# Copies that join a turned chunk, moved from VectorE to ScalarE in a two-layer encoder trunk

## The chip, the cores and the metric

One core of one Trainium2 chip. The time is that of one execution on the device, in microseconds (us); shown are the median and the extremes of several runs, and one further execution was taken by the hardware profiler. Lower is better.

## The reference: what is computed

A trunk of two layers over a sequence of 256 frames with 1024 features, all in float32. Each layer is a half-step SwiGLU feed-forward block (FFN), a mixer (a causal convolution branch and latent attention, gated and merged) and a second half-step FFN:

```
def _swiglu(h, w_gate, w_up, w_down):
    return (jax.nn.silu(h @ w_gate) * (h @ w_up)) @ w_down
...
for l in range(DEPTH):                      # 2
    x = x + 0.5 * _swiglu(_rms_norm(x, ffn1_norm[l]), ...)
    h = _rms_norm(x, mix_norm[l])
    ...                                     # conv branch, attention branch, gates
    x = x + y @ w_out[l]
    x = x + 0.5 * _swiglu(_rms_norm(x, ffn2_norm[l]), ...)
```

The FFN's inner width is 2816. The change touches the four FFNs alone (two in each of two layers).

## The kernel before

**Products from halves.** Each float32 operand is split into a high half, rounded for TensorE (`whi`, `hThi`, `gThi`), and a low half, the remainder (`wlo`, `hTlo`, `gTlo`). A product is three matmuls: high by high, high by low and low by high (lines 829 to 831). ScalarE makes the high halves by a copy that rounds (weights: line 1344), VectorE the low halves by a subtraction (weights: line 1854; activations: line 1861).

**The FFN.** The inner width is cut into 11 chunks of 256 columns, c = 0 to 10; the frames into two tiles, t = 0 and 1. For a chunk, TensorE forms gate and up (`gate_up`), ScalarE applies silu to the gate (line 1443), VectorE multiplies the two, `mul(c, t)` (line 1963), and the result `gu` has to be turned, since the down product needs it with the inner width on the partitions. Chunks 4, 5 and 7, 8 are formed in pairs by a scheme of seven block products; their results lie in `kept` and join the same path. A down product of chunk c comes about two chunks later on TensorE, so that the turning can go on meanwhile.

**How chunks 0 to 9 are turned.** `split_planes(c, t)` on ScalarE (line 1497) separates the float32 words of `gu` into two planes of 16-bit halves (`planes`, in `qkT`). SP sends them through one DMA transpose, `plane_turn` (line 537), into `turned` (also in `qkT`). `join(c)` on VectorE (line 1978) puts the 16-bit halves together again as float32 words in `g_turned` (in `gates`). `round_joined(c)` on ScalarE (line 1505) makes `gThi`, `rest_joined(c)` on VectorE (line 1861) makes `gTlo`, and TensorE may run the down product of chunk c. There is one buffer of each kind, so SP sends chunk c only when chunk c - 1 is joined (semaphore `joined`), and a join waits until the low half of the chunk before has been taken (`glo`).

**Chunk 10** is turned by TensorE itself, tile by tile (line 1028), with `round_gu` and `rest_gu` behind it. The end of an FFN on TensorE is written out as

```
for t in range(TT):
    gate_up(c, t)
    down(c - 2, t)
    turn(c, t)
    down(c - 1, t)
    down(c, t, last=True)
```

with c = 10: gate and up of chunk 10, down of chunk 8, the turn of chunk 10, down of chunk 9, down of chunk 10.

**Order.** Every engine has its own program, written out by hand, and runs it strictly in order; semaphores tie them together. SP's program loads the weights into a ring of three raw buffers (line 484) and has the transposes between the loads: at an FFN's end it is down weights of chunk 8, transpose of chunk 8, down weights of 9, transpose of 9, down weights of 10. Weights halves have a ring of six. GpSimd computes rotary angles and inverse roots and takes weight halves only in the mixer.

Of the kernel before, what the change touches and what calls it, by code (L numbers as in the profile page):

```python
# [18 lines left out]
ACT = mybir.ActivationFunctionType  # L19
# [5 lines left out]
U16 = mybir.dt.uint16  # L25
# [106 lines left out]
def unit_down(f, c):  # L132

    return UB[f] + AT[("D", c)]
# [36 lines left out]
def trunk(nc, a):  # L171
    with ExitStack() as ctx:
# [3 lines left out]
        def sem(name):  # L176
            return ctx.enter_context(nc.semaphore(name))
# [55 lines left out]
        g_turned = flat[:, 3072:3584]  # L233
# [3 lines left out]
        turned = qkT[:, 1, :].bitcast(U16).rearrange("p (j r) -> p j r", r=P)  # L237
# [56 lines left out]
        turned_landed = sem("turned_landed")  # L294
        joined = sem("joined")
# [4 lines left out]
        glo = sem("glo")  # L300
# [81 lines left out]
        def unit_released(eng, l, u):  # L382

            eng.wait_ge(unit_free, l * U_LAYER + u + (RING + 1))

        def raw_slot(l, u):
            return load_index(l, u) % RAW
# [4 lines left out]
        def raw_waits(eng, l, u):  # L392

            eng.wait_ge(raw_landed[raw_slot(l, u)], raw_count(l, u))

        def per_ffn(l, f, c, t):
            return l * (4 * NCH) + c * TT + (2 * NCH * f + t + 1)

        def per_gu(l, f, c, t):

            for b in BLK:
                if b <= c < b + 2:
                    return per_ffn(l, f, b, 0) + (1 if t == 0 else 3)
            return per_ffn(l, f, c, t)
# [7 lines left out]
        def per_turn(l, f, c):  # L412
            return (l * 2 + f) * (NCH - 1) + c + 1

        def per_norm(l, n, t):
            return l * (3 * TT) + (n * TT + t + 1)
# [19 lines left out]
        def gu_bank(c, t):  # L436

            return bank[:, (6 if c in UPPER else 4) + t, :]
# [901 lines left out]
        def _(act):  # L1340
            def rounded(l, u, src):

                act.wait_ge(unit_free, l * U_LAYER + u + 1)
                nc.scalar.activation(whi[:, slot(u, RING), 0:USED[u]], src, ACT.Copy).then_inc(whi_ready, 1)  # L1344

            def split(l, u):

                raw_waits(act, l, u)
                rounded(l, u, raw[:, raw_slot(l, u), 0:USED[u]])
# [83 lines left out]
            def ffn(l, f):  # L1433
                def silu(c, t):
                    if t == 0:
                        act.wait_ge(gu_done, per_plain(l, f, c))
                    else:
                        unit_released(act, l, unit_gu(f, c, 1))
                    if c:
                        act.wait_ge(gu_ready, per_gu(l, f, PLAIN[PLAIN.index(c) - 1], t))  # L1440
                    if isinstance(c, int) and c == 0:
                        act.wait_ge(rs_ready, per_norm(l, 2 * f, t))
                    nc.scalar.activation(sgate[:, t, :], gu_bank(c, t)[:, 0:FC], ACT.Silu,  # L1443
                                         scale=rs[:, t:t + 1]).then_inc(silu_ready, 1)
# [53 lines left out]

                def round_joined(c):

                    act.wait_ge(joined, per_turn(l, f, c) + 1)
                    if c >= 2:

                        unit_released(act, l, unit_down(f, c - 2))
                    nc.scalar.activation(gThi[:, (c % 2) * 2:(c % 2) * 2 + 2, :], g_turned.rearrange("p (k n) -> p k n", k=2),
                                         ACT.Copy).then_inc(ghi, 2)

                def round_gu(c, t):
                    act.wait_ge(gtr, (l * 2 + f) * TT + t + 1)
                    nc.scalar.activation(gThi[:, (c % 2) * 2:(c % 2) * 2 + 2, t * P:(t + 1) * P],  # L1510
                                         bank[:, 6 - 2 * t, 0:2 * P].rearrange("p (k n) -> p k n", k=2),
                                         ACT.Copy).then_inc(ghi, 1)
# [25 lines left out]
                down_split(0)  # L1538
                silu(1, 1)
                round_joined(0)  # L1540
                mixed_round()
                split_planes(1, 0)
# [76 lines left out]
                c = NCH - 1  # L1619
                final = (l, f) == (DEPTH - 1, 1)  # L1620
                after = (l, UB[f] + U_FFN) if f == 0 else (l + 1, 0)
                split(l, UB[f] + U_FFN - 1)
                silu(c, 0)
                round_joined(c - 1)
                round_gu(c, 0)
                if not final:
                    split(*after)
# [221 lines left out]
        def _(dve):  # L1849
            def remainder(l, u, src):  # L1850

                dve.wait_ge(whi_ready, l * U_LAYER + u + 1)
                n = USED[u]
                nc.vector.tensor_tensor(wlo[:, slot(u, RING), 0:n], src, whi[:, slot(u, RING), 0:n].bitcast(F32),  # L1854
                                        ALU.subtract).then_inc(wlo_ready, 1)

            def split(l, u):
                remainder(l, u, raw[:, raw_slot(l, u), 0:USED[u]])

            def rest(out, in_, hi):  # L1860
                return nc.vector.tensor_tensor(out, in_, hi.bitcast(F32), ALU.subtract)  # L1861
# [92 lines left out]
            def ffn(l, f):  # L1954
                def mul(c, t):
                    dve.wait_ge(silu_ready, per_gu(l, f, c, t))
                    if c:
                        before = PLAIN[PLAIN.index(c) - 1]
                        if before < NCH - 1:
                            dve.wait_ge(planes_ready, (per_turn(l, f, before) - 1) * TT + t + 1)  # L1960
                    if c == 0:
                        dve.wait_ge(rs_ready, per_norm(l, 2 * f, t))
                    nc.vector.scalar_tensor_tensor(out=gu[:, t, :], in0=gu_bank(c, t)[:, FC:2 * FC],  # L1963
                                                   scalar=rs[:, t:t + 1], in1=sgate[:, t, :], op0=ALU.mult,
                                                   op1=ALU.mult).then_inc(gu_ready, 1)
# [4 lines left out]
                    rest(gTlo[:, (c % 2) * 2:(c % 2) * 2 + 2, t * P:(t + 1) * P],  # L1970
                         bank[:, 6 - 2 * t, 0:2 * P].rearrange("p (k n) -> p k n", k=2), o).then_inc(glo, 1)

                def join(c):

                    dve.wait_ge(turned_landed, per_turn(l, f, c) * 16)
                    if c:
                        dve.wait_ge(glo, per_ffn(l, f, c - 1, 1))
                    nc.vector.tensor_copy(g_turned.bitcast(U16).rearrange("p (n b) -> p b n", b=2),  # L1978
                                          turned.rearrange("p (b j) r -> p b (j r)", b=2)).then_inc(joined, 1)

                def rest_joined(c):

                    dve.wait_ge(ghi, per_ffn(l, f, c, 1))
                    o = slice((c % 2) * 2, (c % 2) * 2 + 2)
                    rest(gTlo[:, o, :], g_turned.rearrange("p (k n) -> p k n", k=2), gThi[:, o, :]).then_inc(glo, 2)

                def gate_split(c, h):
                    split(l, unit_gu(f, c, h))

                def down_split(c):  # L1990
                    split(l, unit_down(f, c))
# [4 lines left out]
                def of_chain(c, name):  # L1996
                    remainder(l, unit_block(f, c, name), chain[1 if name == "T3" else 0])
# [24 lines left out]
                def add_T2(c):  # L2022
                    split_of(c, "T1")
                    add(c, "T2", lower_raw(c, "B22"))
# [80 lines left out]
                    mul(0, 1)  # L2105
                mixed_rows()
                gate_split(2, 1)
                join(0)
                down_split(0)
                mul(1, 0)  # L2110
                mul(1, 1)
# [1 line left out]
                mixed_rest()  # L2113
                gate_split(3, 0)
                mul(2, 0)
                join(1)
                gate_split(3, 1)
                down_split(1)
                of_chain(4, "B11")
# [2 lines left out]
                add_T1(4)  # L2122
                down_split(2)
                of_chain(4, "T1")
                join(2)
                add_T2(4)
                rest_joined(2)
                mul(3, 0)
# [4 lines left out]
                add_T4(4)  # L2133
                lower(4, "B21")
                of_chain(4, "T3")
                join(3)
                of_chain(4, "T4")
                up_first(4)
                down_split(3)
# [6 lines left out]
                block_mul(4, 1)  # L2146
                gate_split(6, 1)
                down_split(4)
                join(4)
                of_chain(7, "B11")  # L2150
                add_T1(7)
                rest_joined(4)
                down_split(5)
                mul(6, 0)
                mul(6, 1)
                join(5)
                of_chain(7, "T1")
                rest_joined(5)
                add_T2(7)
# [3 lines left out]
                add_T4(7)  # L2163
                lower(7, "B21")
                of_chain(7, "T3")
                join(6)
                of_chain(7, "T4")
                gate_first(7)
                down_split(6)
# [6 lines left out]
                block_mul(7, 1)  # L2176
                gate_split(9, 1)
                down_split(7)
                join(7)
                rest_joined(7)  # L2180
                gate_split(10, 0)
                mul(9, 0)
                mul(9, 1)
                join(8)
                gate_split(10, 1)
                rest_joined(8)
                down_split(8)
# [1 line left out]
                c = NCH - 1  # L2189
                final = (l, f) == (DEPTH - 1, 1)  # L2190
                after = (l, UB[f] + U_FFN) if f == 0 else (l + 1, 0)
                split(l, UB[f] + U_FFN - 1)
                mul(c, 0)
                join(c - 1)
                rest_joined(c - 1)
                rest_gu(c, 0)
                if not final:
                    split(*after)
# [242 lines left out]
            for l in range(DEPTH):  # L2441
# [32 lines left out]
                residual(l, 1, 1, 2, UM + U_MIX - 1)  # L2474
                rest_of(2, 1)
                ffn(l, 1)


# [39 lines left out]
```

## Time and profile before

| | us |
|---|---|
| median of 3 runs | 1038.76 |
| lowest, highest | 1037.18, 1040.77 |
| profiled execution, its own time | 1037.37 |
| its span, first to last instruction | 1035.6 |
| TensorE busy | 1022.3 (99% of the span) |
| VectorE busy | 845.9 (82%) |
| ScalarE busy | 661.2 (64%) |
| GpSimd busy | 332.9 (32%) |

How to read it: the busy time of an engine says how full it is, not whether it sets the time. For that the views needed are who waited for whom, and the timeline of single instructions around a wait. In a timeline row the first number is the start in us from the span's start, the second the duration; a bracket at the end gives the idle time of that engine before the row and what ended it. Matmul durations overlap each other. SPq is SP's queue, on which a row is the issue of a DMA; landing comes later.

### The profile page before, as it was taken

To read this page: it belongs to the slowest core of one execution; us is meant where nothing else is said; L and a number is where in the kernel's file an instruction comes from. 1 tells how busy PE (TensorE), PEld (TensorE's weight loads), DVE (VectorE), ACT (ScalarE), POOL (GpSimd) and SP (SyncE) were. 2 spreads that over 40 slices of the span, in tenths; PEclk is the share of its full clock that TensorE was granted. 3 is DMA by queue.
4 is the path that set the end of the run, shared out by engine and by line. 5 is a ranking of instruction groups with operands and counts; after the bars stand their busy time and mean duration, and the time that the engine had idled before them with its cause. 6 is when DMAs were issued, how large, how long until landed. Compare 5 with 4: busy or idle time off the path is not lost.

```text
span 1035.6 us, 13331 instructions
## 1 busy us (share of the span) xinstructions
PE 1022.3 (99%) x4905; PEld 855.1 (83%) x4905; DVE 845.9 (82%) x1008; ACT 661.2 (64%) x836; POOL 332.9 (32%) x258
## 2 busy tenths in 40 slices
PE   9999999999999999999999999999999999999998
PEld 6888887998888888888788888879988888888886
DVE  6998976798976898898589889756989688988972
ACT  6767665586874575667456666646778556656760
POOL 2999400148850100000049990002589300000000
PEclk9999999999999999999999999999999999999999
DMA  8968577555644596748659465875467365947481
GB/s 272 305 195 278 160 219 248 149 197 175 208 163 126 181 338 181 224 133 243 213 156 343 151 224 146 273 230 157 140 213 220 126 172 188 321 151 231 154 227 41
DMA packets 175185, 208.99 MB, mean 202 GB/s; under 512 B 64112, under 2 KB 129936, under 8 KB 175120
## 3 DMA queue, kind: packets, MB, share of 16 engines
q1 hardware_dynamic: 173904, 206.03, 63.8%
q10 hardware_dynamic: 1216, 2.11, 1.0%
q8 instruction: 39, 0.64, 0.3%
q14 instruction: 26, 0.21, 0.1%
HBM read 192.90 MB, written 1.05 MB: 187 GB/s over the span
## 4 chain that ended last, share of the span: by engine, by line
PE 90%; DMA 3%; DVE 3%; ACT 2%; issue 2%; SPq 0%; POOL 0%; DVEq 0%; ACTq 0%
PE bank L829 28%; PE bank L831 28%; PE bank L830 28%; DMA raw<-in_ffn_w_down 2%; DMA qkT<-qkT 1%; PE bank L966 1%; ACT whi L1344 1%; DVE wlo L1854 1%; PE bank L1128 1%; PE bank L1137 1%; PE bank L1158 1%; DVE gates L1978 0%; PE bank L868 0%; PE bank L836 0%; PE bank L1136 0%
## 5 line engine op out<-in xcount | busy, mean ns | idle before, releaser
L1854 DVE TENSOR_TENSOR wlo<-raw,whi 128x2048 fp32r<-128x2048 f32 (+2 forms) x136 | 309.0, 2284 | 29.6 <-ACT whi L1344 29.5
L1344 ACT ACTIVATE whi<-raw 128x2048 fp32r<-128x2048 f32 (+2 forms) x160 | 302.8, 1909 | 24.9 <-DMA raw<-in_ffn_w_down 16.9
L829 PE MATMUL bank<-whi,hThi 128*128 128x512 f32 (+1 forms) x816 | 316.1, 387 | 0.0
L831 PE MATMUL bank<-whi,hTlo 128*128 128x512 f32 (+1 forms) x816 | 311.4, 382 | 0.0
L830 PE MATMUL bank<-wlo,hThi 128*128 128x512 f32 (+1 forms) x816 | 311.3, 381 | 0.0
L697 POOL TENSOR_TENSOR small<-small,expo 128x1 f32<-128x1 f32 (+3 forms) x20 | 30.1, 1506 | 479.4 <-DVE small L1895 442.6
L831 PEld LDWEIGHTS bank<-whi,hTlo 128*128 128x128 f32 x816 | 153.2, 188 | 29.8
L829 PEld LDWEIGHTS bank<-whi,hThi 128*128 128x128 f32 x816 | 153.3, 188 | 28.6
L830 PEld LDWEIGHTS bank<-wlo,hThi 128*128 128x128 f32 x816 | 153.4, 188 | 28.3
L829 PE MATMUL bank<-whi,gThi 128*128 128x512 f32 (+1 forms) x416 | 163.0, 392 | 6.9 <-DVE gTlo L1861 6.9
L831 PE MATMUL bank<-whi,gTlo 128*128 128x512 f32 (+1 forms) x416 | 161.9, 389 | 0.0
L830 PE MATMUL bank<-wlo,gThi 128*128 128x512 f32 (+1 forms) x416 | 161.7, 389 | 0.0
L811 POOL TENSOR_TENSOR wlo<-raw,whi 128x2048 fp32r<-128x2048 f32 x24 | 110.1, 4607 | 21.7 <-ACT whi L1344 21.5
L2233 DVE SCALAR_TENSOR_TENSOR bank<-shared,vec,bank 128x256 f32<-128x256 f32 x240 | 98.1, 479 | 0.2
L829 PEld LDWEIGHTS bank<-whi,gThi 128*128 128x128 f32 x416 | 78.5, 189 | 23.5 <-DVE gTlo L1861 7.8
L831 PEld LDWEIGHTS bank<-whi,gTlo 128*128 128x128 f32 x416 | 78.4, 188 | 16.5
L830 PEld LDWEIGHTS bank<-wlo,gThi 128*128 128x128 f32 x416 | 78.6, 189 | 15.7
L1854 DVE TENSOR_TENSOR wlo<-htok,whi 128x2048 fp32r<-128x2048 f32 x32 | 73.2, 2287 | 10.1 <-ACT whi L1344 10.1
L715 POOL TENSOR_TENSOR small<-expo 128x1 f32<-128x1 f32 x72 | 74.2, 1030 | 5.9
L1344 ACT ACTIVATE whi<-htok 128x2048 fp32r<-128x2048 f32 x32 | 61.2, 1911 | 21.0 <-DVE htok L2002 17.2
L1497 ACT ACTIVATE qkT<-gates 128x512 uint16<-128x512 uint16 x80 | 48.6, 623 | 29.6 <-DVE gates L1963 15.7
L1443 ACT ACTIVATE gates<-bank,small 128x256 f32<-128x256 f32 x56 | 26.2, 468 | 50.5 <-PE bank L831 42.8
(201 smaller groups left out, 1355.1 us busy)
## 6 DMA issues: line engine op xcount, KB each, us to landing
raw<-in_ffn_w_down SPq DMA_DIRECT2D x88, 512.0 KB, 4.7
raw<-in_ffn_w_gate SPq DMA_DIRECT2D x68, 512.0 KB, 4.2
raw<-in_ffn_w_up SPq DMA_DIRECT2D x68, 512.0 KB, 5.2
raw<-in_w_in SPq DMA_DIRECT2D x48, 512.0 KB, 4.8
htok<-in_ffn_w_gate SPq DMA_DIRECT2D x16, 512.0 KB, 5.8
heads<-in_ffn_w_up SPq DMA_DIRECT2D x16, 512.0 KB, 6.8
raw<-in_w_out SPq DMA_DIRECT2D x16, 512.0 KB, 4.6
raw<-in_w_in SPq DMA_DIRECT2D x8, 544.0 KB, 5.3
```

Source lines behind the costliest of these rows:

```text
L697: return nc.gpsimd.tensor_tensor(out, in_, expo[:, :].to_broadcast([P, out.shape[-1]]), ALU.pow)
L715: nc.gpsimd.tensor_tensor(small[:, 95:96], expo[:, :], expo[:, :], ALU.mult)
L811: nc.gpsimd.tensor_tensor(wlo[:, slot(u, RING), 0:n], raw[:, raw_slot(l, u), 0:n], whi[:, slot(u, RING), 0:n].bitcast(F32), ALU.subtract). ...
L829: nc.tensor.matmul(out, lh, rh, start=start, stop=False, skip_group_check=skip)
L830: nc.tensor.matmul(out, lh, rl, start=False, stop=False, skip_group_check=skip)
L831: return nc.tensor.matmul(out, ll, rh, start=False, stop=stop, skip_group_check=skip)
L966: ins = nc.tensor.matmul(bank[:, 4 + t, :], left[:, 4 * h + k, t * P:(t + 1) * P], view(right, h, 2048, 4)[:, k, :], start=first and (h, k ...
L1344: nc.scalar.activation(whi[:, slot(u, RING), 0:USED[u]], src, ACT.Copy).then_inc(whi_ready, 1)
L1443: nc.scalar.activation(sgate[:, t, :], gu_bank(c, t)[:, 0:FC], ACT.Silu, scale=rs[:, t:t + 1]).then_inc(silu_ready, 1)
L1497: nc.scalar.activation(planes[:, :, :, t, :], words, ACT.Copy).then_inc(planes_ready, 1)
L1854: nc.vector.tensor_tensor(wlo[:, slot(u, RING), 0:n], src, whi[:, slot(u, RING), 0:n].bitcast(F32), ALU.subtract).then_inc(wlo_ready, 1)
L2233: ins = nc.vector.scalar_tensor_tensor(out=o, in0=i, scalar=w, in1=o, op0=ALU.mult, op1=ALU.add)
```

## The change

`join(c)` no longer exists on VectorE. The same copy, with the same two waits, is now the first part of `round_joined(c)` on ScalarE, so the join of every chunk stands directly ahead of its rounding. And at the end of an FFN two programs are reordered: on ScalarE `round_joined(9)` stands ahead of the rounding of the last down weights and of the silu of chunk 10, not behind both; on VectorE `rest_joined(9)` and `mul(10, 0)` stand ahead of the low half of those weights. SP's, TensorE's and GpSimd's programs are as they were.

```
 def round_joined(c):                                   # ScalarE
+    act.wait_ge(turned_landed, per_turn(l, f, c) * 16)
+    if c:
+        act.wait_ge(glo, per_ffn(l, f, c - 1, 1))
+    nc.scalar.activation(g_turned.bitcast(U16).rearrange("p (n b) -> p b n", b=2),
+                         turned.rearrange("p (b j) r -> p b (j r)", b=2), ACT.Copy).then_inc(joined, 1)
     act.wait_ge(joined, per_turn(l, f, c) + 1)
...
 c = NCH - 1                                            # ScalarE, end of an FFN
+round_joined(c - 1)
 split(l, UB[f] + U_FFN - 1)
 silu(c, 0)
-round_joined(c - 1)
 round_gu(c, 0)
...
-def join(c):                                           # VectorE
-    dve.wait_ge(turned_landed, per_turn(l, f, c) * 16)
-    if c:
-        dve.wait_ge(glo, per_ffn(l, f, c - 1, 1))
-    nc.vector.tensor_copy(g_turned.bitcast(U16).rearrange("p (n b) -> p b n", b=2),
-                          turned.rearrange("p (b j) r -> p b (j r)", b=2)).then_inc(joined, 1)
...
 c = NCH - 1                                            # VectorE, end of an FFN
+rest_joined(c - 1)
+mul(c, 0)
 split(l, UB[f] + U_FFN - 1)
-mul(c, 0)
-join(c - 1)
-rest_joined(c - 1)
 rest_gu(c, 0)
```

The nine other calls `join(0)` to `join(8)` are gone from VectorE's program; nothing else there moves.

How the rows stand on ScalarE at the end of the first FFN, before. The first row is the splitting of chunk 9 into planes, then the high half of the down weights of chunk 8, the rounding of chunk 8, the high halves of the down weights of 9 and 10, the silu of chunk 10, and the rounding of chunk 9:

```order
L1497 ACTIVATE qkT<-gates 128x4x128 x2
L1344 ACTIVATE whi<-raw 128x2048
L1505 ACTIVATE gThi<-gates 128x512
L1344 ACTIVATE whi<-raw 128x2048 x2
L1443 ACTIVATE gates<-bank,small 128x256
L1505 ACTIVATE gThi<-gates 128x512
L1510 ACTIVATE gThi<-bank 128x2x128
```

And with the change (the new join is L1504, the rounding L1510, chunk 10's rounding L1515):

```order
L1497 ACTIVATE qkT<-gates 128x4x128 x2
L1344 ACTIVATE whi<-raw 128x2048
L1504 ACTIVATE gates<-qkT 128x2x512
L1510 ACTIVATE gThi<-gates 128x512
L1344 ACTIVATE whi<-raw 128x2048
L1504 ACTIVATE gates<-qkT 128x2x512
L1510 ACTIVATE gThi<-gates 128x512
L1344 ACTIVATE whi<-raw 128x2048
L1443 ACTIVATE gates<-bank,small 128x256
L1515 ACTIVATE gThi<-bank 128x2x128
```

Chunk 9's rounding has moved up past the silu and one weight unit, and both roundings have their join in front.

VectorE at the same place, before. The first row is `mul(9, 0)` and `mul(9, 1)` around the low half of a gate unit, then chunk 8's join and low half, three weight units, and chunk 10's product ahead of chunk 9's join and low half:

```order
L1963 SCALAR_TENSOR_TENSOR gates<-bank,small,gates 128x256 x2
L1978 COPY gates<-qkT 128x2x512
L1854 TENSOR_TENSOR wlo<-raw,whi 128x2048
L1861 TENSOR_TENSOR gTlo<-gates,gThi 128x512
L1854 TENSOR_TENSOR wlo<-raw,whi 128x2048 x3
L1963 SCALAR_TENSOR_TENSOR gates<-bank,small,gates 128x256
L1978 COPY gates<-qkT 128x2x512
L1861 TENSOR_TENSOR gTlo<-gates,gThi 128x512
L1861 TENSOR_TENSOR gTlo<-bank,gThi 128x2x128
```

And with the change (weights L1859, low halves L1866, products L1968):

```order
L1968 SCALAR_TENSOR_TENSOR gates<-bank,small,gates 128x256 x2
L1859 TENSOR_TENSOR wlo<-raw,whi 128x2048
L1866 TENSOR_TENSOR gTlo<-gates,gThi 128x512
L1859 TENSOR_TENSOR wlo<-raw,whi 128x2048 x2
L1866 TENSOR_TENSOR gTlo<-gates,gThi 128x512
L1968 SCALAR_TENSOR_TENSOR gates<-bank,small,gates 128x256
L1859 TENSOR_TENSOR wlo<-raw,whi 128x2048
L1866 TENSOR_TENSOR gTlo<-bank,gThi 128x2x128
```

The two joins are gone, and the last weight unit has gone from ahead of chunk 10's product to behind it.

## Rows read from the trace of the kernel before

**Rows 1.** The page: busy time of the engines, and the granted clock in 40 slices.
```profile
PE 1022.3 (99%) x4905; PEld 855.1 (83%) x4905; DVE 845.9 (82%) x1008; ACT 661.2 (64%) x836; POOL 332.9 (32%) x258
...
PEclk9999999999999999999999999999999999999999
```

**Rows 2.** What TensorE waited for: us in total, times, longest us.
```profile
PE bank L829 <- DVE gTlo L1861: 6.9, 4, 1.7
...
PE bank L1028 <- DVE gates L1963: 0.9, 2, 0.6
```

**Rows 3.** Timeline of TensorE, end of the first FFN.
```profile
166.61 0.44 PE L1028 MATMUL bank<-ident,gates 128*128 128x128 f32 x2 [0.22 <-DVE gates L1963]
168.77 0.50 PE L829 MATMUL bank<-whi,gThi 128*128 128x512 f32 x1 [1.72 <-DVE gTlo L1861]
```

**Rows 4.** Timeline of SP's queue, same place: transpose of chunk 9, last down weights.
```profile
154.56 1.23 SPq L537 DMA_TRANSPOSE qkT<-qkT  x1
156.68 0.81 SPq L484 DMA_DIRECT2D raw<-in_ffn_w_down  x2
```

**Rows 5.** Landing of single transposes issued at 154.56, 486.73 and 990.35.
```profile
DMA to landing us min/median/max: 3.0/3.0/3.0
...
DMA to landing us min/median/max: 3.8/3.8/3.8
...
DMA to landing us min/median/max: 7.5/7.5/7.5
```

**Rows 6.** Timeline of VectorE, end of the first FFN.
```profile
163.87 2.29 DVE L1854 TENSOR_TENSOR wlo<-raw,whi 128x2048 fp32r<-128x2048 f32 x1 [1.86 <-ACT whi L1344]
166.08 0.48 DVE L1963 SCALAR_TENSOR_TENSOR gates<-bank,small,gates 128x256 f32<-128x256 f32 x1
166.47 0.73 DVE L1978 COPY gates<-qkT 128x1024 uint16<-128x1024 uint16 x1
```

**Rows 7.** Timeline of ScalarE, end of the first FFN.
```profile
156.20 0.61 ACT L1505 ACTIVATE gThi<-gates 128x512 fp32r<-128x512 f32 x1
...
161.92 1.92 ACT L1344 ACTIVATE whi<-raw 128x2048 fp32r<-128x2048 f32 x1 [3.30 <-DMA raw<-in_ffn_w_down]
163.74 0.45 ACT L1443 ACTIVATE gates<-bank,small 128x256 f32<-128x256 f32 x1
167.29 0.63 ACT L1505 ACTIVATE gThi<-gates 128x512 fp32r<-128x512 f32 x1 [3.09 <-issue]
```

**Rows 8.** Groups by line and shape: busy us, mean ns, idle before and releasers.
```profile
L1978 DVE COPY gates<-qkT 128x1024 uint16<-128x1024 uint16 x40 | 30.1, 753 | 2.8 <-DMA qkT<-qkT 2.6
...
L1505 ACT ACTIVATE gThi<-gates 128x512 fp32r<-128x512 f32 x40 | 25.0, 626 | 32.6 <-issue 18.2 <-DVE gates L1978 14.5
...
L1400 ACT ACTIVATE qkT<-x 128x1024 uint16<-128x1024 uint16 x3 | 3.2, 1058 | 10.6 <-DVE x L1950 10.6
```

**Rows 9.** Timeline around chunk 6 in the first FFN: rounding, low half, TensorE's use.
```profile
131.53 0.62 ACT L1505 ACTIVATE gThi<-gates 128x512 fp32r<-128x512 f32 x1
...
133.87 0.69 DVE L1861 TENSOR_TENSOR gTlo<-gates,gThi 128x512 fp32r<-128x512 f32 x1
...
136.31 0.39 PE L829 MATMUL bank<-whi,gThi 128*128 128x512 f32 x1
```

**Rows 10.** Timeline, end of the second FFN: rounding of chunk 8, last weights' load.
```profile
488.37 0.61 ACT L1505 ACTIVATE gThi<-gates 128x512 fp32r<-128x512 f32 x1
...
489.29 1.05 SPq L484 DMA_DIRECT2D raw<-in_ffn_w_down  x2
```

**Rows 11.** Timeline, end of the fourth FFN: transpose of chunk 8, and what follows.
```profile
990.35 1.52 SPq L537 DMA_TRANSPOSE qkT<-qkT  x1
...
997.97 1.15 ACT L1497 ACTIVATE qkT<-gates 128x512 uint16<-128x512 uint16 x2 [0.52 <-DVE gates L1963]
...
1000.84 0.61 ACT L1505 ACTIVATE gThi<-gates 128x512 fp32r<-128x512 f32 x1
...
1000.87 0.81 SPq L484 DMA_DIRECT2D raw<-in_ffn_w_down  x2
```

More of the change, by code:

```diff
@@ L2107, in ffn @@
                 gate_split(2, 1)
-                join(0)
                 down_split(0)
@@ L2115, in ffn @@
                 mul(2, 0)
-                join(1)
                 gate_split(3, 1)
@@ L2124, in ffn @@
                 of_chain(4, "T1")
-                join(2)
                 add_T2(4)
@@ L2135, in ffn @@
                 of_chain(4, "T3")
-                join(3)
                 of_chain(4, "T4")
@@ L2148, in ffn @@
                 down_split(4)
-                join(4)
                 of_chain(7, "B11")
@@ L2155, in ffn @@
                 mul(6, 1)
-                join(5)
                 of_chain(7, "T1")
@@ L2165, in ffn @@
                 of_chain(7, "T3")
-                join(6)
                 of_chain(7, "T4")
@@ L2178, in ffn @@
                 down_split(7)
-                join(7)
                 rest_joined(7)
@@ L2183, in ffn @@
                 mul(9, 1)
-                join(8)
                 gate_split(10, 1)
```

## The prediction

> **What bounds the kernel now.** The profiled execution took 1037.37 us, 1035.6 of it span, against a median of 1038.76 in the three timed runs; the sum below is made on the profiled one and then taken off the median. I read the page's busy shares first: TensorE is busy for 1022.3 us, 99%, and the granted clock stands in its top tenth in all 40 slices [rows 1]. So nothing that happens on the other engines counts unless it opens or closes a gap on TensorE. The next view is who TensorE waited for [rows 2]: one wait stands out, 6.9 us in 4 pieces of 1.7, for VectorE's low half of a turned chunk (`gTlo`), and beside it 0.9 us in 2 pieces for VectorE's product `gu`. Four pieces, four feed-forward blocks (FFN): the timeline at the end of the first FFN shows the place [rows 3]. TensorE turns tile 0 of chunk 10 at 166.61 for 0.44 us, then stands still for 1.72 us until chunk 9's low half is there at 168.77. The other three ends have the same 1.72.
>
> Why is it late? Chunk 9 had been sent to the DMA transpose at 154.56 [rows 4], and that transpose takes 3.0 us to land [rows 5], so it lay there from 157.6. But VectorE ran its join only at 166.47 [rows 6], because in its program order the low half of the last down weights (163.87 for 2.29) and `mul(10, 0)` (166.08) stand ahead; those weights reached ScalarE only at 161.92, after 3.30 us of waiting for their DMA [rows 7]. ScalarE rounds at 167.29, VectorE subtracts, TensorE goes on. The gap is thus about order, not about load.
>
> **The change part by part.**
>
> *The copy changes engine.* VectorE loses 40 copies of 753 ns, 30.1 us [rows 8]. ScalarE gains 40. The trace has no such join there; the nearest row is its own copy of 128x1024 uint16, 1058 ns [rows 8], which reads with stride 2 and writes dense, where the join does the reverse. Bounds: 0.75 us (the copy as VectorE does it) and 2.1 us (twice the row, if the half-word writes cost a cycle more each). I take 1.06. The Trainium skill speaks against this move: "ScalarE: Activation LUTs", Rules for kernel authors, gives plain elementwise work to VectorE because it is faster per element in 16-bit types. The rows agree as to the instruction: 0.305 us more for each copy. By that rule alone the sum would be 40 x 0.305 = 12.2 us slower; whether it is depends on who waits, which is a rival below.
>
> *The eight joins of chunks 0 to 7 in each FFN* I cost at nothing. ScalarE idled 32.6 us in front of its 40 roundings, 14.5 of it put down to the join it now does itself [rows 8], against 40 x 1.06 = 42.3 us added. What remains is absorbed where ScalarE next waits for TensorE. The cover at its thinnest is chunk 6: in the first FFN its rounding starts at 131.53, its low half ends at 133.87 + 0.69 = 134.56, and TensorE wants it at 136.31 [rows 9], 1.75 us later. Here the join goes in front of the rounding, which then ends at 131.53 + 1.06 + 0.07 + 0.62 = 133.28 (0.07 is the step between dependent instructions, as from 166.47 + 0.73 on VectorE to 167.29 on ScalarE, [rows 6, 7]): still before VectorE comes to the low half at 133.87. If this cover were gone, each such place would cost what the copy costs above 1.75 us, so nothing at 1.06.
>
> *The join of chunk 8* costs something, through a queue. SP may send chunk 9 to the transpose only when chunk 8 is joined. VectorE had done this by 154.5; now ScalarE does it where its rounding stood, at 156.20 [rows 7]: done at 157.26, so SP issues at 157.33 instead of 154.56. On SP the load of the last down weights is queued behind: 1.23 us of issue [rows 4] plus 0.04, so 158.60 instead of 156.68, 1.92 later. From that issue to ScalarE's pass over these weights took 161.92 - 156.68 = 5.24 us, hence 163.84. Second FFN: rounding at 488.37, load now at 488.37 + 1.13 + 1.27 = 490.77 instead of 489.29, 1.48 later [rows 10]. The third repeats the first, 1.9 later. Fourth: rounding at 1000.84, load at 1003.24 instead of 1000.87, 2.37 later [rows 11]; here ScalarE's split of chunk 9 at 997.97 had already waited for the landing of chunk 8, 7.5 us after its issue at 990.35 (the row names VectorE's product, which ended in the same tenth), [rows 5, 11], and that issue waits for chunk 7's join, about 1.0 later now; so the fourth may be 3.4 later.
>
> *The new order at the end.* On ScalarE chunk 9 is joined and rounded ahead of those weights: landed at 157.33 + 3.0 = 160.3, rounded by 160.3 + 1.06 + 0.07 + 0.63 + 0.07 = 162.1, before the weights are there at 163.84. On VectorE `mul(10, 0)` is ahead of the weights' low half. From the pass's start it takes 1.82 to the silu (161.92 to 163.74), 0.45 for the silu, 0.06 to hand over: 2.33, where it took 166.08 - 161.92 = 4.16. So 1.83 us is won back on the product, against 1.92, 1.48, 1.9 and 2.4 to 3.4 lost on the load. The product and with it TensorE's turn move by +0.09, -0.35, +0.07 and +0.5 to +1.6.
>
> *The low half of the last weights* moves behind the product: 166.17 + 0.48 + 2.2 = 168.9 with the small low half of chunk 10 ending at 169.3. TensorE wants both after turn and chunk 9, at 166.70 + 0.44 + 12 products of 0.227 = 169.9. Hidden, by 0.6 us.
>
> *The sum.* Chunk 9's low half is done by 163, so the 1.72 us gap behind the turn goes; the turn itself is late by the shifts above. Gains: 1.72 - 0.09 = 1.63; 1.72 + 0.35 = 2.07; 1.65; and 0.1 to 1.2, of which I take 0.7, since only part of a queue's delay should reach a landing that already has traffic ahead of it. Together **6.0 us**. 1037.37 - 6.0 = 1031.4 for the profiled one, 1038.76 - 6.0 = **1032.8 us** for the median. If the load were not delayed at all, the gaps and the 0.9 us of waits for the product would go: 7.8 us, the low bound, 1031.0.
>
> **The rivals.** A measurement of this kernel tells about 0.3%, 3.1 us, from no change.
>
> (a) *The last weights take the place of the chunk.* Same mechanism, larger price: if ScalarE's join costs 2.1 us, chunk 9's send and the load behind it are 1.05 later in each FFN, 2.1 in the fourth. The gain falls to 6.0 - 5.3 = 0.7: 1038.1, no change. At 1.3 us per join it would still be 4.8. For it: no row shows these half-word writes on ScalarE. Against: its rows follow the element count whatever the type (512 of f32 take 626 ns, 1024 of uint16 take 1058, [rows 8]).
>
> (b) *Slower: chunk 9 lands late, and ScalarE stands in front of it.* The join now precedes the weights and the silu in ScalarE's order, so a late landing holds up both. The chunk-9 landings took 3.0 to 3.8 us, but one of chunk 8 took 7.5 [rows 5]. With 7.5: landed 164.8, rounded 166.6, weights 166.5 to silu and product, turn at 169.4, chunk 9 at 169.8 instead of 168.77: 1.0 us lost. Likewise 0.6, 1.2 and 1.7 to 2.7 in the others, about 5 in all: 1043.8. It decides from a landing time of 6.4 us. Against it: chunk 9 is sent when the load before it, issued 5 us or more earlier, has landed, and the one after it comes behind.
>
> (c) *ScalarE was the wrong engine*, the mechanism behind the skill's rule: delays of the 40 copies add up instead of being absorbed, up to 40 x 0.305 - 6.0, 1045. It needs the waits for TensorE that resynchronise ScalarE to be shorter than 1 us; chunk 6's 1.75 us speaks against it.
>
> **How the numbers follow.** Forecast as worked out, with a gain of 4 to 7.8 us: 0.70. A middle case, in which a term is missed by up to 4 us (rival (a) in part or in full, or part of the eight joins): 0.18, of it 0.06 still with a gain above 3.1. Rival (b): 0.08. Rival (c): 0.04. So faster 0.76, same 0.12, slower 0.12. The low end is 7.8 us and a microsecond of scatter of the median, 1030.0; the high end takes in rival (a) nearly whole, 1037.5; what is left out is the rest of (a), (b) and (c).
>
> **What would show it.** In the new profile: ScalarE's join row near 1.06 us x40; TensorE's wait of 6.9 us for `gTlo` gone or below 1; its wait for `gu` in front of the turn up from 0.9 to perhaps 2; SP's transpose of chunk 9 about 2.8 us later and the load right behind it; ScalarE still waiting for that load after it has rounded chunk 9; VectorE's busy time down by 30. The prediction is wrong if TensorE's turn at an FFN's end comes more than 1 us later than before, or if a new wait of TensorE stands inside an FFN.

## The result and the profile after

The change took 1030.11 us (median of 4, 1028.5 to 1030.88) against 1039.05 us before (1037.18 to 1040.77) in the same comparison: ratio 0.9912, 95% interval 0.9891 to 0.9933, 8.9 us faster. Forecast were 6.0. Two later comparisons on two other occasions, with 15 runs of before each, gave 0.9942 (0.9929 to 0.9954) and 0.9949 (0.9935 to 0.9962): 6.3 and 5.8 us. The direction was right; how 6 and 9 go together is most of what follows.

The profiled execution after took 1028.5 us, its span 1026.6, 9.0 less than before. The busy shares and clock of the page, which answer to [rows 1]:

```profile
PE 1018.3 (99%) x4905; PEld 853.3 (83%) x4905; DVE 821.0 (80%) x968; ACT 714.2 (70%) x876; POOL 319.2 (31%) x258
...
PEclk9999999999999999999999999999999999999999
```

VectorE lost 40 instructions and 24.9 us of busy time (its 40 joins took 30.1, but rows that overlap count once), ScalarE gained 40. Who TensorE waited for, after; the columns are us in total, times, longest:

```profile
PE bank L1028 <- DVE gates L1968: 2.8, 4, 0.9
PE bank L836 <- DVE zero L2419: 1.2, 1, 1.2
```

The wait of 6.9 us for `gTlo` [rows 2] is gone from the list; the wait for the product `gu` is up from 0.9 to 2.8 us and now comes at all four ends. In place of [rows 8], ScalarE's new join and the rounding behind it:

```profile
L1504 ACT ACTIVATE gates<-qkT 128x1024 uint16<-128x1024 uint16 x40 | 54.5, 1362 | 2.5 <-DMA qkT<-qkT 2.5
...
L1510 ACT ACTIVATE gThi<-gates 128x512 fp32r<-128x512 f32 x40 | 25.3, 633 | 3.6 <-issue 0.4
```

The join takes 1.36 us, not 1.06. ScalarE's 32.6 us of idling in front of the roundings shrank to 3.6, with 2.5 more in front of the joins. The end of the first FFN, ScalarE's timeline (for [rows 7]):

```profile
154.92 1.35 ACT L1504 ACTIVATE gates<-qkT 128x1024 uint16<-128x1024 uint16 x1
156.35 0.63 ACT L1510 ACTIVATE gThi<-gates 128x512 fp32r<-128x512 f32 x1
156.89 1.90 ACT L1344 ACTIVATE whi<-raw 128x2048 fp32r<-128x2048 f32 x1
159.43 1.37 ACT L1504 ACTIVATE gates<-qkT 128x1024 uint16<-128x1024 uint16 x1 [0.63 <-DMA qkT<-qkT]
160.88 0.63 ACT L1510 ACTIVATE gThi<-gates 128x512 fp32r<-128x512 f32 x1
163.00 1.92 ACT L1344 ACTIVATE whi<-raw 128x2048 fp32r<-128x2048 f32 x1 [1.49 <-DMA raw<-in_ffn_w_down]
164.82 0.45 ACT L1443 ACTIVATE gates<-bank,small 128x256 f32<-128x256 f32 x1
```

SP's queue at the same place, for [rows 4], and TensorE, for [rows 3]:

```profile
156.34 1.23 SPq L537 DMA_TRANSPOSE qkT<-qkT  x1
157.62 1.06 SPq L484 DMA_DIRECT2D raw<-in_ffn_w_down  x2
```

```profile
165.84 0.44 PE L1028 MATMUL bank<-ident,gates 128*128 128x128 f32 x2 [0.73 <-DVE gates L1968]
166.03 0.48 PE L829 MATMUL bank<-whi,gThi 128*128 128x512 f32 x1
```

The whole FFN starts 1.28 us earlier here (its first L829 product at 20.79, before at 22.07), so for a comparison 1.28 goes on top of each time: the transpose of chunk 9 stands at 157.62 instead of 154.56, the last weights' load at 158.90 instead of 156.68 (2.2 later), TensorE's turn at 167.12 instead of 166.61 (0.5 later), and chunk 9 at 167.31 instead of 168.77 (1.46 earlier). Chunk 9 is rounded 1.5 us before the last weights land; the product is now what TensorE waits for.

Chunk 6, the thinnest cover, as in [rows 9]:

```profile
130.25 1.37 ACT L1504 ACTIVATE gates<-qkT 128x1024 uint16<-128x1024 uint16 x1
...
131.70 0.64 ACT L1510 ACTIVATE gThi<-gates 128x512 fp32r<-128x512 f32 x1
...
132.59 0.69 DVE L1866 TENSOR_TENSOR gTlo<-gates,gThi 128x512 fp32r<-128x512 f32 x1
...
135.03 0.39 PE L829 MATMUL bank<-whi,gThi 128*128 128x512 f32 x1
```

Low half ready at 133.28, wanted at 135.03: 1.75 us, as before. The stretch of 600 matmuls ahead of each of the four turns takes 135.77 us in this profile as in that of the kernel before, so nothing inside an FFN became slower.

**Where the 9.0 us of the two spans lie.** Measured from each FFN's first product of chunk 1 to chunk 9, so that what went before is left out, the four ends gained 1.46, 1.98, 1.10 and 1.37: 5.9 us. To the last product of the FFN it is 1.48, 2.00, 2.78 and 1.45. The third has 1.7 us more, and they are in before: behind its 1.72 us gap TensorE was granted half its clock. The stretches of before, 1 us each (columns: length, then busy us and count of each engine, and the granted clock in the third column from the end):

```profile
679.00:680.00 1.00, 0.91 (x4) 0.76 (x5) 0.37 (x2) 1.00 (x1) 0.00 (x0) 1.00 0.79 190
680.00:681.00 1.00, 1.00 (x5) 0.81 (x4) 0.55 (x1) 0.42 (x1) 0.00 (x0) 0.69 0.38 110
681.00:682.00 1.00, 1.00 (x3) 0.79 (x3) 1.00 (x1) 0.00 (x0) 0.00 (x0) 0.50 0.65 225
682.00:683.00 1.00, 1.00 (x4) 0.73 (x3) 0.88 (x1) 0.00 (x0) 0.00 (x0) 0.50 0.85 282
683.00:684.00 1.00, 1.00 (x4) 0.79 (x3) 0.00 (x0) 0.00 (x0) 0.00 (x0) 0.61 0.68 224
684.00:685.00 1.00, 1.00 (x6) 0.80 (x5) 0.00 (x0) 0.00 (x0) 0.00 (x0) 1.00 0.80 245
```

0.50 is the 1.2 GHz level: matmuls of 512 columns start every 0.43 us instead of every 0.227, and the stretch costs 1.7 us. TensorE is busy in it, so no view of waits shows the loss; the page's clock line, averaged over 26 us, doesn't either. The remaining 1.3 us are at the start, where ten dummy matmuls took 3.84 us before and 2.32 after:

```profile
4.89 3.84 PE L836 MATMUL bank<-zero 128*128 128x512 bf16 x10
```

```profile
4.74 2.32 PE L836 MATMUL bank<-zero 128*128 128x512 bf16 x10
```

That is the clock too. Before, the first eight of the ten start 0.43 us apart, as in the stretch above, and the last two 0.26 and 0.21; after, all of them start 0.21 to 0.22 us apart. The trace's record of the clock begins at 7.95 us before and at 4.66 after, so the view prints 1.00 for this place and hides it. Both programs are the same up to here: this 1.3 us is chance and no gain of the change. Together 5.9 + 0.1 + 1.7 + 1.3 = 9.0, of which 3.0 are TensorE's clock.

### The profile page after: what moved, and what is told of

Its sections match the earlier page's. It is cut to its first block and busy times, and to the rows that moved or that the text cites. A ratio compares the mean times of both kernels' runs of the same rounds, so it can differ in the third digit from the quotient of the medians.

```text
span 1026.6 us, 13331 instructions
## 1 busy us (share of the span) xinstructions
PE 1018.3 (99%) x4905; PEld 853.3 (83%) x4905; DVE 821.0 (80%) x968; ACT 714.2 (70%) x876; POOL 319.2 (31%) x258
## 5 line engine op out<-in xcount | busy, mean ns | idle before, releaser
L1859 DVE TENSOR_TENSOR wlo<-raw,whi 128x2048 fp32r<-128x2048 f32 (+2 forms) x136 | 308.7, 2283 | 22.9 <-ACT whi L1344 22.8
L829 PE MATMUL bank<-whi,hThi 128*128 128x512 f32 (+1 forms) x816 | 316.1, 387 | 0.0
L697 POOL TENSOR_TENSOR small<-small,expo 128x1 f32<-128x1 f32 (+3 forms) x20 | 30.1, 1507 | 484.7 <-DVE small L1900 448.7
L829 PEld LDWEIGHTS bank<-whi,hThi 128*128 128x128 f32 x816 | 153.3, 188 | 28.5
L829 PE MATMUL bank<-whi,gThi 128*128 128x512 f32 (+1 forms) x416 | 162.2, 390 | 0.0
L829 PEld LDWEIGHTS bank<-whi,gThi 128*128 128x128 f32 x416 | 78.1, 188 | 15.4
L1859 DVE TENSOR_TENSOR wlo<-htok,whi 128x2048 fp32r<-128x2048 f32 x32 | 73.3, 2291 | 21.4 <-ACT whi L1344 21.4
L715 POOL TENSOR_TENSOR small<-expo 128x1 f32<-128x1 f32 x72 | 63.0, 874 | 5.9
```

Source lines behind the costliest of these rows:

```text
L697: return nc.gpsimd.tensor_tensor(out, in_, expo[:, :].to_broadcast([P, out.shape[-1]]), ALU.pow)
L715: nc.gpsimd.tensor_tensor(small[:, 95:96], expo[:, :], expo[:, :], ALU.mult)
L829: nc.tensor.matmul(out, lh, rh, start=start, stop=False, skip_group_check=skip)
```

## The experiments

Three sets, each with its own runs of before beside it. All ratios are to these.

**The kernel before once more** (no edit), to see whether the stretch of low clock was one accident.

> The kernel before once more, nothing edited, for its clock. Of the 9.0 us between the two spans, 6.0 are gaps at the four FFN ends; 1.3 lie in the first 9 us (ten filler matmuls took 3.84 us before, 2.32 after) and 1.5 to 1.7 in a stretch of the third FFN right behind its 1.72 us gap, where the granted clock was 0.5. Theory A: the stretch of low clock comes with the gaps, run by run: the runs here show a mean clock of 0.997 to 0.999, and the new trace has another such stretch, always just behind an FFN-end gap; the slow start is chance and is as likely here as not. Theory B: both are accidents of that one profile: clock 1.000 in all runs here, and the median is then nearer 1036 than 1039. Time by A 1039, by B 1036.

Measured: 1036.3 against 1034.63 us for before (ratio 1.0012, 1.0003 to 1.0021; the same kernel, so 0.1% is what such a comparison leaves). The profiled execution had a mean clock of 0.997 and two stretches, behind the first and the fourth gap, 1.7 us each; the start was quick (2.32 us). Behind the gap at the end of the first FFN:

```profile
168.00:169.00 1.00, 1.00 (x5) 0.81 (x4) 0.44 (x1) 0.53 (x1) 0.00 (x0) 0.73 0.17 41
169.00:170.00 1.00, 1.00 (x4) 0.81 (x3) 1.00 (x1) 0.00 (x0) 0.00 (x0) 0.50 0.65 215
170.00:171.00 1.00, 1.00 (x3) 0.71 (x3) 0.99 (x1) 0.00 (x0) 0.00 (x0) 0.50 0.99 351
171.00:172.00 1.00, 1.00 (x4) 0.80 (x3) 0.00 (x0) 0.00 (x0) 0.00 (x0) 0.56 0.98 346
```

Theory A holds as to the place and the clock: 11 of the 12 executions had a mean clock of 0.997 or 0.998, one had 1.000. The time is the one that theory B gave, 1036, but not for B's reason; before itself stood 4 us lower here than in the first comparison.

**All copies moved, no order changed.**

```
 # ScalarE, end of an FFN; the change with
-round_joined(c - 1)
 split(l, UB[f] + U_FFN - 1)
 silu(c, 0)
+round_joined(c - 1)
 # VectorE
-rest_joined(c - 1)
-mul(c, 0)
 split(l, UB[f] + U_FFN - 1)
+mul(c, 0)
+rest_joined(c - 1)
```

> All joins on ScalarE, but the order at the FFN ends as before (rounding of chunk 9 behind silu and last weights, product behind their low half). My theory (order at the ends is all; the move itself delays chunk 9's send and the load behind it): the last weights' pass starts 2.3 us later, TensorE's turn 2.3 later, chunk 9's low half about 0.8 later, so 3 to 4 us slower than before: 1042 to 1043. Rival (a lighter VectorE is what pays): faster than before, 1035 or less.

Measured: 1042.68 against 1034.63, ratio 1.0077 (1.0065 to 1.0089): slower, as expected and by twice as much. TensorE's waits:

```profile
PE bank L1028 <- DVE gates L1968: 10.7, 4, 2.9
...
PE bank L829 <- DVE gTlo L1866: 0.6, 4, 0.2
```

11.3 us of waits against 7.8, the 3.5 forecast. The profile has three stretches of low clock, behind the second, third and fourth gap, and a mean clock of 0.995, which all five executions have; most executions of before have 0.998, the value of one stretch. Two stretches more are 3.4 us. About 1 us of the 8.0 is not accounted for. The move of the copies alone is a loss.

**Only the order changed.** All joins stay on VectorE; `join(9)` stands between its last two weight units.

```
 # before, with: VectorE
 down_split(8)
+join(9)
 down_split(9)
+rest_joined(9)
+mul(10, 0)
 split(l, UB[f] + U_FFN - 1)
-mul(10, 0)
-join(9)
-rest_joined(9)
 # ScalarE
+round_joined(9)
 split(l, UB[f] + U_FFN - 1)
 silu(10, 0)
-round_joined(9)
```

> All joins stay on VectorE (chunk 9's now between its last two weight units), with the new order at the ends on both engines. My theory: chunk 9 is sent as early as before, the last weights land as early as before, and with the product ahead of their low half neither the turn nor chunk 9 waits: the 1.72 us gaps and the waits for the product (2.8 us with the change) both go; 2 to 3 us below the change as made: 1027 to 1028. Rival (the move of the copies carries part of the gain): 1031 or more, TensorE waiting inside the FFNs for VectorE.

Measured: 1025.51 against 1034.63, ratio 0.991 (0.9898 to 0.9923). No wait of TensorE is left at any FFN end, and mean clock is 1.000. At the first end the turn runs at 164.82 and chunk 9 starts 0.14 us later. It was run again beside the change, below. The version has three moves (the join on VectorE, the rounding on ScalarE, the product on VectorE); how much each carries by itself was not run.

**Only chunk 9 joined on ScalarE**, chunks 0 to 8 on VectorE, with the change's order at the ends.

```
 # before, with: ScalarE, end of an FFN
+join_here(9)                 # the change's copy, with its two waits
+round_joined(9)
 split(l, UB[f] + U_FFN - 1)
 silu(10, 0)
-round_joined(9)
 # VectorE
+rest_joined(9)
+mul(10, 0)
 split(l, UB[f] + U_FFN - 1)
-mul(10, 0)
-join(9)
-rest_joined(9)
```

> Joins of chunks 0 to 8 on VectorE, only chunk 9's on ScalarE, order at the ends as in the change. My theory: what the change loses is the join of chunk 8 in ScalarE's order; with it back on VectorE chunk 9 is sent about 2.5 us earlier and the turn waits no more: 1027 to 1028, as the version with the order only. Rival (it is the copy on ScalarE in front of the last weights that makes the product late): 1030, waits of 2.8 us for the product remain.

Measured: 1025.66, ratio 0.9911 (0.9898 to 0.9924), no wait at the ends. A 1.36 us copy on ScalarE in front of the last weights costs nothing; what costs is the join of chunk 8 there, which holds back chunk 9's transpose and the load queued behind it on SP. In this version SP issues the two at 153.30 and 155.42, against 156.34 and 157.62 with the change:

```profile
153.30 1.23 SPq L537 DMA_TRANSPOSE qkT<-qkT  x1
155.42 0.81 SPq L484 DMA_DIRECT2D raw<-in_ffn_w_down  x2
```

The version takes the joins of chunks 0 to 7 back to VectorE as well; that they carry none of it follows from the 600 matmuls ahead of each turn, 135.77 us in all thirteen profiles. The rival is out.

**The change again.**

> The change as made, nothing edited, beside the others on one chip. Two terms of theory: gaps at the FFN ends fall from about 7.8 us to 2.8 us (here 5.0, with the one short wait less), and the low-clock stretches (1.7 us each, 1 or 2 in a run of before) go: 2.6 us on average. Together 7 to 8 us below before, ratio 0.992 to 0.993. Rival (the clock has nothing to do with the change): 5 us, 0.995.

Measured: 1028.77 against 1035.02, ratio 0.9942 (0.9929 to 0.9954), waits for the product 2.4 us, clock 1.000. 6.3 us: more than the 5 of waits alone, less than 7 to 8. The forecast took one or two stretches for each execution of before; the mean clocks of the 15 beside it show one each in ten of them (0.998); the other five have 0.999 or 1.000. The ratio alone can't rule out the rival's 0.995; the next experiment does.

**The gap of before filled with dummy matmuls.**

```
 turn(c, t)
+if t == 0:
+    for _ in range(6):
+        nc.tensor.matmul(bank[:, 7, :], zero[:, 0:P], zero[:, :], start=True, stop=True)
 down(c - 1, t)
```

> The kernel before, with six dummy matmuls (zeros, 128x512 in bf16, into a bank whose content is no longer read) behind TensorE's turn of tile 0 of chunk 10, that is inside the 1.72 us gap; they take some 1.4 us of it and no data changes. If the standstill of TensorE is what brings the granted clock down: no stretch of low clock in the trace, mean clock 1.000, and 1.5 to 3 us less than before although nothing else waits less (ratio 0.997 to 0.9985). If the stretches come from something else at the FFN end: clock 0.997 to 0.998 as before, same time within 0.1%.

Measured: 1033.38 against 1035.02, ratio 0.9983 (0.9974 to 0.9992). The data come hardly earlier (chunk 9's first product follows the turn's start by 1.8 to 2.2 us at the four ends, in the three profiles of before by 1.9 to 2.2); TensorE just doesn't stand still. At the first end, with five of the six dummies recorded:

```profile
164.85 0.38 PE L1028 MATMUL bank<-ident,gates 128*128 128x128 f32 x2
165.28 1.24 PE L1082 MATMUL bank<-zero 128*128 128x512 bf16 x5
166.73 0.50 PE L829 MATMUL bank<-whi,gThi 128*128 128x512 f32 x1 [0.21 <-DVE gTlo L1864]
```

No stretch of low clock, mean 1.000 in all 11 executions; of the 15 of before beside them, 12 are below 1.000. The 11 lie within 1.4 us (1032.5 to 1034.0), the 15 within 3.6 (1032.9 to 1036.5), and the three of before at 1.000 have a median of 1033.5, against the filled kernel's 1033.4. So standing still brings the clock down, and part of this kernel's scatter is how often it does.

**The change with the product behind the weights' low half.**

```
 rest_joined(c - 1)
-mul(c, 0)
 split(l, UB[f] + U_FFN - 1)
+mul(c, 0)
```

> The change, but with VectorE's product of chunk 10 behind the low half of the last weights again, as before. My theory: this half of the reordering won back the 1.83 us that the later load costs, so TensorE's turn waits 2.4 to 2.7 us at each FFN end, 10 us in all against 2.8, and low-clock stretches come back (3 to 5 us): 1.003 to 1.006 of before. Rival (the product's place is of no account, since the join's place decides): same as the change, 0.992.

Measured: 1040.16, ratio 1.0047 (1.0035 to 1.006). Waits and clock as expected: 10.2 us for the product (up to 2.8), two stretches of low clock in the profile. Four of the five executions have its mean clock, 0.997, and one has 0.995. This one line decides whether the change is 6 us faster or 5 us slower.

**The change with a dense write in the join** (all half words from the high plane, so the activations of the down products are not the right ones).

```
-nc.scalar.activation(g_turned.bitcast(U16).rearrange("p (n b) -> p b n", b=2),
-                     turned.rearrange("p (b j) r -> p b (j r)", b=2), ACT.Copy)
+nc.scalar.activation(g_turned.bitcast(U16).rearrange("p (b n) -> p b n", b=2),
+                     turned.rearrange("p (b j) r -> p b (j r)", b=2)[:, 1:2, :].to_broadcast([P, 2, 512]),
+                     ACT.Copy)
```

> The change, with ScalarE's join writing its 1024 half words densely (and taking them all from the plane of high halves, so that the activations that go into the down products of chunks 0 to 9 are not the right ones); same count of elements, same waits. If the every-other-half-word write is what makes the copy 1362 ns where its dense relatives take 1058: the row reads 1040 to 1070 ns, the waits for the product fall from 2.8 to about 1.6 us, and the time is 1.0 to 1.5 us below the change. If it is something else, such as the read from the transposed buffer: 1362 ns and the same time.

Measured: 1027.49 against the change's 1028.77 in the same set, and 1044 ns:

```profile
L1504 ACT ACTIVATE gates<-qkT 128x1024 uint16<-128x1024 uint16 x40 | 41.8, 1044 | 2.5 <-DMA qkT<-qkT 2.5
```

Waits for the product fell to 1.2 us, from 2.4 in the change's profile of this set. The experiment also changes the read, to one plane twice, but ScalarE's dense writes with a read of step 2 take 1058 ns [rows 8]. So writing every other half word is what costs ScalarE 0.32 us per copy. For the change that is about 1.3 us, less sure than the row: two of the five times (1028.85 and 1029.03) lie among the change's own.

**Before, the change and the order-only version side by side once more.**

> The kernel before, a third trace. In the first comparison it stood at 1039.05 us, on the chip of the experiments at 1034.6 to 1035.0, while the change moved by 1 us only. Theory A (low-clock stretches behind gaps, their number by chance, up to four in a run): this trace again has one or more stretches of 1.7 us, each right behind one of the four 1.72 us gaps and nowhere else; span = 1028.3 + 1.3 if the start is slow + 1.7 for each stretch, give or take 0.5, plus what remains of 4 us. Theory B (the first comparison's runs of before were slow for another reason): a span that this does not give.

> The change a third time, for the ratio: 0.994 if the 6 us of the second comparison are right, 0.991 if the 9 us of the first are. By theory A no stretch of low clock behind the FFN ends, whose gaps are below 1 us, and a ratio between the two, since the chip and the moment set how many stretches the kernel before has (none of them: 0.995; two on average: 0.992).

> Joins on VectorE, new order at the ends, beside the change on one chip. My theory: below the change by its remaining waits for the product, 2.4 to 2.8 us, and a few tenths: 3 to 3.5 us. Rival (the two are alike and the 3 us between their medians in two comparisons are scatter of the chip): within 1 us.

Measured, against 1034.93 for before: before again 1035.29 (1.0002, 0.9992 to 1.0011), the change 1029.11 (0.9949, 0.9935 to 0.9962), order only 1025.09 (0.9908, 0.9894 to 0.9921). The profile of before had two stretches, behind the second and fourth gap, the other two none at the FFN ends. (Theirs show a low clock only in the span's last microsecond, after the last matmul.) The formula given for the span (1028.3 + 1.7 per stretch) gives 1031.7 for the 1035.9 measured: it failed by 4 us, because its base took the change's remaining gaps for before's. From the order-only span of 1022.9, with the gaps counted from matmul to matmul (next section): 1022.9 + 4 x 2.02 + 1.2 of waits for the product + 3.4 = 1035.6. By the expectation 0.9949 would be the case of a before without stretches, and that is not so: 13 of the 15 executions beside it have a mean clock of 0.998 or 0.997. By the medians, 5.8 us, the change lies between the cases of no stretch and of two, as the expectation said it would. The change's distance to the order-only version is 4.0 us, where its waits (2.1 us in this profile) and their restarts were to give 3 to 3.5. The order-only version is the fastest kernel of this study.

## Why the prediction was right, and where it missed

The direction and the path were right. The size was not, 6.0 us forecast and 8.9 measured, and the step that failed is the sum: it priced waits alone and put TensorE's clock at nothing, on the word of the page's 40 slices.

*Faster, by closing the gaps behind the turn*: right. The 1.72 us wait is gone at all four ends, chunk 9 is ready 3 us early, and the path to it is the one described.

*The copy at 1.06 us*: mis-sized. It is 1.36, inside the bounds of 0.75 and 2.1; the row taken for it writes densely, and the dense-write experiment gives 1.04. The reason of rival (a), half-word writes, was right; at 1.36 it was worth 1.3 us.

*The eight joins at nothing*: right. No new wait of TensorE stands inside an FFN, and chunk 6 kept its 1.75 us. The 600 matmuls ahead of each turn take 135.77 us with the change as before. VectorE takes 753 ns for the copy and ScalarE 1362. The Trainium skill ("ScalarE: Activation LUTs", Rules for kernel authors) gives relu, max, min, add and mul to VectorE as faster per element in bf16, and this copy of half words agrees. If every such difference counted, the change would have lost 24 us, and it lost none of them, except through the queue of the next point. The joins are still better left on VectorE: order only beats the change.

*The load behind chunk 9's transpose*: right in mechanism, shown by the two versions that keep chunk 8 on VectorE. With the longer copy TensorE's turn moved by +0.5, 0.0, +0.9 and +0.6, where +0.09, -0.35, +0.07 and +0.5 to +1.6 were forecast.

*Turn of 0.44 us, then chunk 9*: a small error the other way. Without a wait the first product follows the turn's start by 0.19 us, since the matmuls overlap, while it was 2.16 before. A gap shown as 1.72 thus costs 2.0. Over four ends this gave 1.0 us back and hid most of the two errors above: 5.9 us gained at the ends, 6.0 forecast.

*The low bound, and the step that failed*: the sum held only waits. "If the load were not delayed at all, the gaps and the 0.9 us of waits for the product would go: 7.8 us, the low bound" was no bound. The order-only version, in which exactly that happens, gained 9.1 and 9.8 us, and 8.4 and 9.1 even against those executions of before that had a mean clock of 1.000. A gap also costs its restart (0.3 us each) and, in some executions, a stretch of low clock behind it of 1.7 us. One such stretch stood in the very trace that the sum was made on, with a mean clock of 0.998, and the prediction read the clock only in the page's 40 slices. Of the 9.0 us between the two profiles 3.0 are clock, 1.7 behind the third gap and 1.3 at the start; the sum had neither. In five profiles with gaps of 1.5 to 2.9 us (before three times, all copies moved, product behind) 10 of 20 gaps have a stretch behind them; in the other eight, with gaps under 1 us or none at the ends (the filled gap among them), none has one there.

*Why 8.9 us once and 6 twice*: the change moved by 1 us between comparisons, before by 4 (1039.05 against 1034.9). For the later comparisons the mean clock of every execution is on record. In the profiles 0.998 is one stretch, 0.997 two and 0.995 three. The 70 executions of before:

| mean granted clock | executions | median us |
|---|---|---|
| 1.000 | 13 | 1033.90 |
| 0.999 | 4 | 1033.78 |
| 0.998 | 43 | 1035.19 |
| 0.997 | 10 | 1037.23 |

So before usually had one stretch, and it cost 1.3 us in the median; two cost 3.3. Against the executions at 1.000 alone (three and two of them, 1033.5 and 1034.2) the change gains 4.7 and 5.1 us: of the 6 us about 5 are standstills with their restarts and 1 is the clock. The first comparison has no such record beyond its one profile, which had one stretch and a slow start. Three of its four timed runs of before (1038.76, 1039.35, 1040.77) are above the highest of the 70, 1038.23. By the prices above, three or four stretches, or two and a slow start, would give such times; whether they had them is not shown, so 2.9 us of its 8.9 have no shown cause. The slow start (3.7 to 3.8 us for ten dummy matmuls instead of 2.3) was in three of thirteen profiles, all of kernels with long gaps, but it precedes every gap. By the spacing of its matmuls TensorE's clock rose about 3 us later there; why is open.

*Rival (b)*, a late landing: did not occur. Chunk 9 landed in 3.1 us. *Rival (c)*: nothing of it.

## What to carry to other kernels

When an engine that is busy 99% stands still at a few places, look there at the program order of the engines that feed it before moving work between them: here the order alone gave 9 to 10 us, the move alone lost 8, and both together gave 6 in the experiments. Follow a moved instruction into every queue whose sender waits for it; the copy itself was free, but one transpose and one load stood behind it. Price a gap on TensorE from matmul start to matmul start, and add the chance of a slow clock behind it; read the clock in stretches of 1 us around each gap, and compare executions with the same mean clock.

## What the hardware did that was not expected

- A standstill of 1.5 to 1.7 us was followed, in 5 of 12 cases in the profiles of before, by 3 to 4 us in which 512-column matmuls started every 0.43 us instead of every 0.227 (granted clock 0.50), at a cost of 1.7 us; filling the standstill with dummy matmuls left none.
- ScalarE copies 1024 half words in 1044 ns when it writes them densely and in 1362 ns when it writes every other one. VectorE makes the second copy in 753 ns.
